# Up projection: GpSimd forms all four weight sums of a chunk, VectorE none

## The chip, the cores and the metric

The kernel is one program on one core of a Trainium2 chip. The metric is device time in microseconds: the median over runs, and beside it one profiled execution whose trace is read here. The engines are called by the profile's short names: PE (matmul), PEld (its weight loads), DVE (VectorE), ACT (ScalarE), POOL (GpSimd) and SP (which issues DMAs).

## The reference, cut to what matters

The whole computation is two layers of a first block (attention, state-space and gated branches, then a feed-forward part) and one layer of a second block (attention and a mixture of experts). The change is in the feed-forward part of the first block, which runs once in each of the two layers, in float32:

```
h = _rmsnorm(x, norm_ffn[l]) * (1 + sc_f) + sh_f
u = _causal_dwconv(h @ ffn_w_up[l], ffn_conv_w[l], ffn_conv_b[l])   # 256 tokens, 1024 -> 2 * 2816, 3 taps
...
x = x + g_f * ((jax.nn.silu(ua) * uv) @ ffn_w_down[l])              # ua, uv: the halves of u
```

## The kernel before, in words

The up projection `h @ ffn_w_up` is cut into 11 chunks per layer. Chunk `up{i}` holds 256 columns of the gate half and the 256 matching columns of the value half, all 1024 rows: 2 MB, loaded by two DMAs on SP into one of four ring slots. A slot is loaded again once the chunk four places ahead of it has been used. Load and release go by the semaphores `landed` and `acc_full`.

Each chunk is a 2 by 2 block product that takes seven block products in place of eight. `up_quarters` names the four quarters of the weights a11, a12, a21, a22 (each 128 partitions by 4 x 256 elements). b11, b12, b21, b22 are quarters of the normalised activations. Four sums of weights are needed per chunk: s1 = a21 + a22, s2 = s1 - a11, a21 <- a11 - a21 (in place) and s4 = a12 - s2. Before the change DVE forms the first three (`up_sums` L2252 and L2256, `up_difference` L2261) and POOL the last one (L1811). There is one buffer each for s1, s2 and s4. Four sums of activations (`tsum`) are formed once per layer.

PE's order is written out by hand. For chunk i it runs `up_middle(i)` (products with s2, with s1, with the new a21), then `up_first(i + 1)` (a11) and `up_next(i + 1)` (a12) of the following chunk, then `up_last(i)` (products with a22 and with s4): seven products of 8 matmuls of 128 columns, all at L1029. PE's waits are: for s2 and s1 a count of `s_ready` (3n + 2), for a21 the next count (3n + 3), for s4 both `s4_ready` and `fifth_out`. `fifth_out` is given by DVE's `up_add(i, 1, 1, 2)`, which takes the s1 product out of its PSUM region before the s4 product is accumulated on it. The end of the s4 product is `up_spent(i)`: it frees the ring slot, lets DVE take the last result (`up_add(i, 0, 1, 2)`, which frees the accumulator) and lets POOL overwrite s4.

Around this run the convolution and the gate of the chunk before. In iteration i, ACT makes the first tap of chunk i - 1 (`up_first_taps`, L1652, four instructions) once DVE has freed its accumulator; DVE adds the other two taps (`up_taps`, L2295, eight scalar_tensor_tensor instructions on SBUF, a `drain` after the fourth); ACT applies silu (L1666); DVE multiplies (`up_gate`, L2304). DVE's order in iteration i is written out: `up_taps(i - 1)`, `up_add(i, 1, 1, 2)`, `up_sums(i + 1)`, `up_take_second(i + 1)`, `up_difference(i + 1)`, `up_gate(i - 1)`, then the wait for `up_spent(i)` and `up_add(i, 0, 1, 2)`. `up_add` (L2310) reads one SBUF tile and one PSUM region; taps and gate read two SBUF tiles. ACT takes the other PSUM results by `up_copy` (L1392).

The sums of chunk 0 stand earlier on DVE: between the additions of `wo0` and of `wo1` to x (L1934), beside PE's `wo1` matmuls, before the norm that precedes the stage.

Of the kernel before, what the change touches and what calls it, by code (L numbers as in the profile page):

```python
# [9 lines left out]
ALU = mybir.AluOpType  # L10
# [211 lines left out]
def ring_table(chunks, first_slot, landed):  # L222

    where, total = {}, list(landed)
    for i, chunk in enumerate(chunks):
        s = (first_slot + i) % SLOTS
        total[s] += 16 * (2 if chunk[1] in TWO_DMAS else 1)
        where[chunk] = (s, total[s])
    return where, total
# [3 lines left out]
LAYER_RING, LAYER_LANDED = ring_table(CHUNKS, 0, [16] * SLOTS)  # L233
# [4 lines left out]
def program(nc, a, consts, put_rows, out):  # L238

    ctx = ExitStack()  # L240
    with ctx:
# [3 lines left out]
        def sem(name):  # L245
            return ctx.enter_context(nc.semaphore(name))
# [8 lines left out]
        def shaped(ap, *shape):  # L255

            if len(shape) == 1:
                return ap
            names = "abcd"[:len(shape)]
            return ap.rearrange(f"p ({' '.join(names)}) -> p {' '.join(names)}", **dict(zip(names, shape)))  # L260
# [37 lines left out]
        def view(offset, *shape):  # L298
            return shaped(area[:, offset:offset + int(np.prod(shape))], *shape)
# [40 lines left out]
        s1, s2, s4 = (view(10752 + 1024 * i, 4, 256) for i in range(3))  # L340
# [100 lines left out]
        landed = [sem(f"landed{s}") for s in range(SLOTS)]  # L441
# [29 lines left out]
        merged_b, merged = sem("merged_b"), sem("merged")  # L471
        u_tap, u_silu, act_ready = (sem(n) for n in ("u_tap", "u_silu", "act_ready"))
        s_ready, s4_ready, t_ready = (sem(n) for n in ("s_ready", "s4_ready", "t_ready"))
        up_second, up_fifth, first_out, main_out, fifth_out, u_done = (
            sem(n) for n in ("up_second", "up_fifth", "first_out", "main_out", "fifth_out", "u_done"))
# [21 lines left out]
        def up_quarters(slot):  # L497

            w = shaped(ring[:, slot, :], KT, 2, 256)
            return w[:, 0:4, 0], w[:, 4:8, 0], w[:, 0:4, 1], w[:, 4:8, 1]  # L500

        def up_spent(l, i):

            b = LU.buf[f"up{i}"]
            return acc_full[b], l * LU.per_full[b] + LU.full[f"up{i}"] + 5
# [154 lines left out]
        def _(pe):  # L660
# [53 lines left out]
            for l in range(DEPTH):  # L714
# [318 lines left out]
                def up_first(i):  # L1033

                    arrived(f"up{i}")
                    a11, _, _, _ = up_quarters(LAYER_RING[l, f"up{i}"][0])
                    open_acc(f"up{i}")
                    if i > 1:
                        pe.wait_ge(main_out, 3 * (11 * l + i - 1))
                    up_product(up_regions(i)[0], a11, b11, acc_full[LU.buf[f"up{i}"]], True, 2 * KT * l + KT if i == 0 else None)  # L1040

                def up_next(i):

                    _, a12, _, _ = up_quarters(LAYER_RING[l, f"up{i}"][0])
                    up_product(up_regions(i)[1], a12, b21, up_second, True, 2 * KT * l + KT + 4 if i == 0 else None)
# [751 lines left out]
        @block.gpsimd  # L1797
        def _(pool):
            pool.memset(ones, 1.0)
            pool.memset(tab, 0.0)  # L1800
            pool.memset(cwide, 0.0)
            pool.memset(epsc[:, 0:1], EPS)
            pool.memset(epsc[:, 1:2], 1.0).then_inc(fill, 1)
            for l in range(DEPTH):
                for i in range(11):
                    n = 11 * l + i
                    a12 = up_quarters(LAYER_RING[l, f"up{i}"][0])[1]
                    pool.wait_ge(s_ready, 3 * n + 2)
                    if n:
                        pool.wait_ge(*(up_spent(l, i - 1) if i else up_spent(l - 1, 10)))  # L1810
                    pool.tensor_tensor(s4, a12, s2, ALU.subtract).then_inc(s4_ready, 1)  # L1811
# [5 lines left out]
        def _(dve):  # L1817
            D_ = dve.drain
            tt, ts, stt = dve.tensor_tensor, dve.tensor_scalar, dve.scalar_tensor_tensor
# [85 lines left out]
            for l in range(DEPTH):  # L1905
                cc, rc = cols[:, l, :], rows[:, l, :]

                def full(use, piece):
                    b = LU.buf[use]
                    dve.wait_ge(acc_full[b], l * LU.per_full[b] + LU.full[use] + piece + 1)  # L1910
                    return acc[b]
# [6 lines left out]
                def free(use):  # L1918
                    return acc_free[LU.buf[use]], 1
# [12 lines left out]
                def add_to_x(src, j0, k0, gain):  # L1932
                    for j in range(2):
                        last = stt(xT[:, k0 + j, :], src[:, SEQ * (j0 + j):SEQ * (j0 + j) + SEQ], gain[:, k0 + j:k0 + j + 1],  # L1934
                                   xT[:, k0 + j, :], ALU.mult, ALU.add)
                    last.then_inc(x_new, 1)
# [175 lines left out]
                for c in range(4):  # L2112
                    dve.wait_ge(tap0, 16 * l + 4 * c + 4)
                    for k in (2, 1, 0):
                        d = 3 - k
                        for j in range(4):
                            f = 4 * c + j
# [124 lines left out]
                        ada(10)  # L2242
                ada(11)

                def up_sums(i):

                    slot, value = LAYER_RING[l, f"up{i}"]
                    dve.wait_ge(landed[slot], value)
                    a11, _, a21, a22 = up_quarters(slot)
                    if i:  # L2250
                        dve.wait_ge(up_fifth, 11 * l + i)
                    tt(s1, a21, a22, ALU.add).then_inc(s_ready, 1)  # L2252
                    D_()
                    if 11 * l + i:
                        dve.wait_ge(s4_ready, 11 * l + i)
                    tt(s2, s1, a11, ALU.subtract).then_inc(s_ready, 1)  # L2256

                def up_difference(i):

                    a11, _, a21, _ = up_quarters(LAYER_RING[l, f"up{i}"][0])  # L2260
                    tt(a21, a11, a21, ALU.subtract).then_inc(s_ready, 1)  # L2261

                for i in range(2):
                    for j in (0, 2):
                        add_to_x(full(f"wo{i}", j + 1), j, 4 * i + j, gmh)
                    D_().then_inc(*free(f"wo{i}"))
                    if i == 0:
                        up_sums(0)
                        up_difference(0)
                        tt(mod[:, 40:48], modr[:, 40:48], cc[:, V_ADA + 40:V_ADA + 48], ALU.add)  # L2270
                        D_()
                        stt(affn, mod[:, 32:40], 1.0, cc[:, V_NF:V_NF + KT], ALU.add, ALU.mult)
# [15 lines left out]
                def up_taps(i):  # L2288

                    dve.wait_ge(u_tap, 44 * l + 4 * i + 4)  # L2290
                    for k in (1, 0):
                        d = 2 - k
                        for j in range(4):
                            f = (0, FT)[j // 2] + 2 * i + j % 2
                            last = stt(u4[:, i % 2, j, d:], c4[:, i % 2, j, 0:SEQ - d],  # L2295
                                       cc[:, V_FW + 2 * FT * k + f:V_FW + 2 * FT * k + f + 1], u4[:, i % 2, j, d:], ALU.mult, ALU.add)
                        if k:
                            D_()
                    last.then_inc(u_done, 1)

                def up_gate(i):

                    dve.wait_ge(u_silu, 11 * l + i + 1)
                    tt(act[:, 2 * i:2 * i + 2, :].rearrange("p h n -> p (h n)"), sl[:, i % 2, :],  # L2304
                       u4[:, i % 2, 2:4, :].rearrange("p h n -> p (h n)"), ALU.mult).then_inc(act_ready, 1)

                def up_add(i, v, t, region):

                    part = c4[:, i % 2, 2 * v:2 * v + 2, P * t:P * t + P]
                    return tt(part, part, shaped(up_regions(i)[region], 2, P), ALU.add)  # L2310

                def up_take_second(i):

                    dve.wait_ge(first_out, 11 * l + i + 1)
                    dve.wait_ge(up_second, 11 * l + i + 1)
                    up_add(i, 0, 0, 1)

                up_take_second(0)
                for i in range(11):
                    n = 11 * l + i  # L2320
                    if i:
                        up_taps(i - 1)
                    dve.wait_ge(main_out, 3 * n + 2)
                    dve.wait_ge(up_fifth, n + 1)
                    up_add(i, 1, 1, 2).then_inc(fifth_out, 1)
                    if i < 10:
                        up_sums(i + 1)
                        up_take_second(i + 1)
                        up_difference(i + 1)
                    if i:  # L2330
                        up_gate(i - 1)
                    dve.wait_ge(*up_spent(l, i))
                    up_add(i, 0, 1, 2).then_inc(*free(f"up{i}"))
# [304 lines left out]
```

## Time and profile before

| what | value |
|---|---|
| median of 3 runs | 1886.16 us (1885.9 to 1890.07) |
| the profiled execution | 1884.9 us, of which its span 1881.9 us |
| PE busy | 1828.4 us, 97% of the span |
| DVE, ACT, POOL busy | 743.6 us (40%), 449.1 us (24%), 54.7 us (3%) |
| mean granted TensorE clock | 0.998 |

The span runs from the first to the last instruction; the other 3.0 us of the profiled execution lie around it. A busy share is an average over the whole span, so the rows below are read stage by stage. The up projection lies between 412 and 551 us in the first layer and between 1007 and 1146 us in the second.

### The profile page before, as it was taken

What the parts mean: (1) busy time and instruction counts of PE and PEld (TensorE: products, weight loads), DVE (VectorE), ACT (ScalarE), POOL (GpSimd) and SP (SyncE); (2) the same over time, 40 slices, a digit from 0 to 9 for tenths busy, and PEclk for the clock granted to TensorE, in tenths of its full rate; (3) what the DMA queues carried; (4) which work ended last, traced back from release to release, by engine and by line L of the source; (5) the groups of instructions that cost most, each with busy time, mean ns of one, the idle gap of its engine ahead of it and who ended that gap; (6) DMA issues with size and microseconds to landing.
All of it is one profiled execution on the core that took longest, in us unless ns stands there. A gap on an engine that the chain in (4) does not pass through costs nothing.

```text
span 1881.9 us, 23036 instructions
## 1 busy us (share of the span) xinstructions
PE 1828.4 (97%) x9790; PEld 1306.2 (69%) x9790; DVE 743.6 (40%) x1295; ACT 449.1 (24%) x974; POOL 54.7 (3%) x31
## 2 busy tenths in 40 slices
PE   6999999999999999999999999999999999999996
PEld 3487787889998658688789999856863444434432
DVE  5452267356662344237636663034241111111112
ACT  4253122213320254312202331014321111111112
POOL 0000000002110000000001220000000000000000
PEclk9999999999999999999999999999999999999999
DMA  9762364364446575237255544463349999999993
GB/s 387 278 214 100 134 229 148 115 224 158 158 178 257 205 252 172 96 134 268 90 180 178 180 167 153 146 223 126 143 158 428 428 427 427 427 427 428 428 428 125
DMA packets 137445, 443.43 MB, mean 236 GB/s; under 512 B 8832, under 2 KB 58240, under 8 KB 123520
## 3 DMA queue, kind: packets, MB, share of 16 engines
q1 hardware_dynamic: 134912, 438.26, 61.5%
q10 hardware_dynamic: 2432, 3.71, 0.5%
q8 instruction: 77, 1.26, 0.3%
q14 instruction: 24, 0.20, 0.0%
HBM read 440.12 MB, written 1.84 MB: 235 GB/s over the span
## 4 chain that ended last, share of the span: by engine, by line
PE 91%; DVE 4%; ACT 2%; DMA 1%; DVEq 1%; issue 1%; SPq 0%; PEldq 0%; ACTq 0%; PEld 0%
PE acc L733 20%; PE acc L1267 12%; PE acc L1029 10%; PE acc L743 8%; PE aux L1306 6%; PE acc L1096 4%; PE aux L1096 4%; PE acc L1254 3%; PE acc L1118 3%; PE aux L1029 2%; PE aux L664 2%; PE pmod L1029 2%; PE acc L1315 2%; PE aux L1315 2%; PE acc L1009 1%; DMA ring<-in_ada_first 1%
## 5 line engine op out<-in xcount | busy, mean ns | idle before, releaser
L733 PE MATMUL acc<-hT,ring 128*128 128x256 f32 x1280 | 282.8, 380 | 0.0
L733 PEld LDWEIGHTS acc<-hT,ring 128*128 128x128 f32 x1280 | 240.8, 190 | 38.0 <-issue 6.2
L1267 PE MATMUL acc<-ring,yT 128*64 128x512 f32 x512 | 169.2, 594 | 0.0
L743 PE MATMUL acc<-ring,hT 128*128 128x512 f32 (+1 forms) x352 | 148.6, 580 | 0.5 <-ACT hT L1465 0.5
L2573 DVE TENSOR_TENSOR xT<-xT,acc 128x1024 f32<-128x1024 f32 x17 | 20.8, 1221 | 290.6 <-PE acc L1315 290.6
L743 PEld LDWEIGHTS acc<-ring,hT 128*128 128x128 f32 x352 | 66.2, 190 | 76.3 <-issue 75.6
L1876 DVE SCALAR_TENSOR_TENSOR ring<-ring,cspread 128x1024 f32<-128x1024 f32 x80 | 93.2, 1221 | 60.5 <-DMA ring<-in_ada_rest 60.5
L1267 PE MATMUL acc<-area,yT 128*64 128x512 f32 x384 | 112.9, 594 | 0.0
L1267 PEld LDWEIGHTS acc<-ring,yT 128*64 128x64 f32 x512 | 52.4, 137 | 74.5 <-issue 74.5
L1392 ACT ACTIVATE area<-aux 128x512 f32<-128x512 f32 (+3 forms) x65 | 41.7, 676 | 236.3 <-PE aux L664 230.7
L2295 DVE SCALAR_TENSOR_TENSOR area<-gates,vectors,area 128x255 f32<-128x255 f32 (+1 forms) x176 | 73.3, 479 | 48.9 <-ACT area L1652 47.3
L1029 PE MATMUL acc<-zb,ring 128*128 128x128 f32 x704 | 85.9, 275 | 1.1 <-ACT gates L1392 1.1
L1306 PE MATMUL aux<-ring,area 128*64 128x512 f32 x256 | 85.0, 595 | 0.7 <-ACT area L1392 0.7
L1811 POOL TENSOR_TENSOR area<-ring,area 128x1024 f32<-128x1024 f32 x22 | 53.9, 2449 | 1083.5 <-DVE area L2256 840.7
L1029 PE MATMUL acc<-hT,ring 128*128 128x128 f32 x704 | 82.4, 275 | 1.0 <-ACT hT L1465 1.0
L1029 PEld LDWEIGHTS acc<-zb,ring 128*128 128x128 f32 x704 | 82.1, 192 | 1.5 <-issue 1.5
L1096 PE MATMUL acc<-area,ring 128*128 128x256 f32 x352 | 82.8, 379 | 0.0
L1096 PE MATMUL aux<-area,ring 128*128 128x256 f32 x352 | 82.8, 379 | 0.0
L1029 PEld LDWEIGHTS acc<-hT,ring 128*128 128x128 f32 x704 | 80.4, 192 | 1.8 <-issue 1.8
L1096 PEld LDWEIGHTS aux<-area,ring 128*128 128x128 f32 x352 | 66.9, 190 | 9.1
L1254 PEld LDWEIGHTS acc<-hT,zb 128*128 128x128 f32 x544 | 63.3, 192 | 14.0 <-issue 12.6
L1096 PEld LDWEIGHTS acc<-area,ring 128*128 128x128 f32 x352 | 66.7, 190 | 9.0
(417 smaller groups left out, 2626.6 us busy)
## 6 DMA issues: line engine op xcount, KB each, us to landing
ring<-in_w_in SPq DMA_DIRECT2D x34, 2048.0 KB, 9.8
ring<-in_ffn_w_up SPq DMA_DIRECT2D x44, 1024.0 KB, 7.7
ring<-in_ada_rest SPq DMA_DIRECT2D x20, 2048.0 KB, 8.0
ring<-in_w_up SPq DMA_DIRECT2D x17, 2048.0 KB, 18.9
ring<-in_w_down SPq DMA_DIRECT2D x17, 2048.0 KB, 18.4
ring<-in_w_gate SPq DMA_DIRECT2D x16, 2048.0 KB, 15.6
area<-in_w_up SPq DMA_DIRECT2D x12, 2048.0 KB, 19.2
area<-in_w_down SPq DMA_DIRECT2D x12, 2048.0 KB, 17.8
```

The source lines that it names most:

```text
L733: mm = pe.matmul(acc[LU.buf[use]][:, SEQ * j:SEQ * j + SEQ], w[:, k, c0:c0 + P], x[:, k, :], start=(k == 0), stop=(k == n - 1))
L743: mm = pe.matmul(acc[LU.buf[use]][:, at:at + width], x[:, k, P * t:P * t + P], w[:, k, :], start=(k == 0), stop=(k == n - 1))
L1029: mm = pe.matmul(dst[:, P * j:P * j + P], w[:, k, P * j:P * j + P], x[:, k, :], start=(opens and k == 0 and j == 0), stop=(k == 3), skip_g ...
L1096: mm = pe.matmul(dst, w[:, k - k0, P * f:P * f + P], act[:, k, :], start=(k == 0 and f % 2 == 0), stop=(k == FT - 1), skip_group_check=True)
L1118: mm = pe.matmul(acc[b][:, 512 * t:512 * t + width], hT[:, k, P * t:P * t + P], w[:, k, :], start=(k == 0), stop=(k == KT - 1))
L1254: mm = pe.matmul(acc[bank][:, P * k:P * k + P], h2t[:, t, P * k:P * k + P], pm[:, b, t].rearrange("p e c -> p (e c)"), start=(t == 0), sto ...
L1267: mm = pe.matmul(dst[CAP * e:CAP * e + CAP, :], xg[:, b, k, CAP * e:CAP * e + CAP], w[:, k, :], start=(k == 0), stop=(k == KT - 1))
L1306: mm = pe.matmul(aux[CAP * e:CAP * e + CAP, 512 * n:512 * n + 512], heT[:, k, CAP * e:CAP * e + CAP], w[:, k, 512 * n:512 * n + 512], star ...
L1315: mm = pe.matmul((acc[bank], aux)[t][:, 512 * n:512 * n + 512], pmT[:, b, P * t:P * t + P], ygs[:, 512 * n:512 * n + 512], start=True, sto ...
L1811: pool.tensor_tensor(s4, a12, s2, ALU.subtract).then_inc(s4_ready, 1)
L1876: last = stt(w[:, j, :], w[:, j, :], 1.0, cspread, ALU.mult, ALU.mult, accum_out=modr[:, 4 * i + j:4 * i + j + 1])
L2295: last = stt(u4[:, i % 2, j, d:], c4[:, i % 2, j, 0:SEQ - d], cc[:, V_FW + 2 * FT * k + f:V_FW + 2 * FT * k + f + 1], u4[:, i % 2, j, d:], ...
```

## The change

POOL now forms s1, s2 and the new a21 ahead of s4 in its loop. It waits for the weights, for the end of the s1 product of the chunk before (`up_fifth`; in chunk 0 for the first merged half, `merged`), and has a `drain` after s1 and one after a21. DVE's `up_sums` and `up_difference` are gone, the ones of chunk 0 too. PE's program and its waits are unchanged: `s_ready` is now counted up by POOL.

```diff
             for l in range(DEPTH):
                 for i in range(11):
                     n = 11 * l + i
-                    a12 = up_quarters(LAYER_RING[l, f"up{i}"][0])[1]
-                    pool.wait_ge(s_ready, 3 * n + 2)
+                    slot, value = LAYER_RING[l, f"up{i}"]
+                    a11, a12, a21, a22 = up_quarters(slot)
+                    pool.wait_ge(landed[slot], value)
+                    if i:
+                        pool.wait_ge(up_fifth, n)
+                    else:
+                        pool.wait_ge(merged, 2 * l + 1)
+                    pool.tensor_tensor(s1, a21, a22, ALU.add).then_inc(s_ready, 1)
+                    pool.drain()
+                    pool.tensor_tensor(s2, s1, a11, ALU.subtract).then_inc(s_ready, 1)
+                    pool.tensor_tensor(a21, a11, a21, ALU.subtract).then_inc(s_ready, 1)
+                    pool.drain()
                     if n:
                         pool.wait_ge(*(up_spent(l, i - 1) if i else up_spent(l - 1, 10)))
                     pool.tensor_tensor(s4, a12, s2, ALU.subtract).then_inc(s4_ready, 1)
...
-                def up_sums(i):
-
-                    slot, value = LAYER_RING[l, f"up{i}"]
-                    dve.wait_ge(landed[slot], value)
-                    a11, _, a21, a22 = up_quarters(slot)
-                    if i:
-                        dve.wait_ge(up_fifth, 11 * l + i)
-                    tt(s1, a21, a22, ALU.add).then_inc(s_ready, 1)
-                    D_()
-                    if 11 * l + i:
-                        dve.wait_ge(s4_ready, 11 * l + i)
-                    tt(s2, s1, a11, ALU.subtract).then_inc(s_ready, 1)
-
-                def up_difference(i):
-
-                    a11, _, a21, _ = up_quarters(LAYER_RING[l, f"up{i}"][0])
-                    tt(a21, a11, a21, ALU.subtract).then_inc(s_ready, 1)
-
                 for i in range(2):
                     for j in (0, 2):
                         add_to_x(full(f"wo{i}", j + 1), j, 4 * i + j, gmh)
                     D_().then_inc(*free(f"wo{i}"))
                     if i == 0:
-                        up_sums(0)
-                        up_difference(0)
                         tt(mod[:, 40:48], modr[:, 40:48], cc[:, V_ADA + 40:V_ADA + 48], ALU.add)
...
                     up_add(i, 1, 1, 2).then_inc(fifth_out, 1)
                     if i < 10:
-                        up_sums(i + 1)
                         up_take_second(i + 1)
-                        up_difference(i + 1)
                     if i:
                         up_gate(i - 1)
```

## Rows read from the trace of the kernel before

**Rows 1.** The page: span, then busy us, share and instructions of an engine.

```profile
span 1881.9 us, 23036 instructions
PE 1828.4 (97%) x9790; PEld 1306.2 (69%) x9790; DVE 743.6 (40%) x1295; ACT 449.1 (24%) x974; POOL 54.7 (3%) x31
```

**Rows 2.** Waits of PE, whole span: waiter <- releaser: us, times, longest.

```profile
PE aux L678 <- ACT area L1403: 9.0, 1, 9.0
...
PE acc L1029 <- ACT gates L1392: 1.1, 2, 0.6
...
PE acc L1029 <- ACT hT L1465: 1.0, 2, 0.5
```

**Rows 3.** Windows of chunks 1 to 9, both layers: length, busy per engine, PEclk, DMA.

```profile
428.42:541.00 112.58, 112.58 (x1010) 112.58 (x1009) 77.45 (x136) 38.40 (x82) 21.32 (x9) 1.00 0.51 169
...
1023.65:1136.20 112.55, 112.55 (x1010) 112.55 (x1010) 77.44 (x135) 38.37 (x82) 21.30 (x9) 1.00 0.51 169
```

**Rows 4.** Chain that ended last, chunk 3 of layer 0: start, us, what.

```profile
453.40 1.79 PE acc L1029 x16
455.18 1.79 PE pmod L1029 x16
456.97 7.15 PE acc L1029 x64
464.12 1.79 PE pmod L1029 x16
```

**Rows 5.** Timeline of the same chunk: start, us, engine, line, out<-in, count [idle before].

```profile
453.43 0.42 DVE L2310 TENSOR_TENSOR gates<-gates,aux 128x256 f32<-128x256 f32 x1 [1.35 <-PE aux L1029]
453.54 2.37 POOL L1811 TENSOR_TENSOR area<-ring,area 128x1024 f32<-128x1024 f32 x1 [10.14 <-PE aux L1029]
453.89 2.08 ACT L1652 ACTIVATE area<-gates,vectors 128x256 f32<-128x256 f32 x4 [1.86 <-DVE gates L2310]
...
456.01 3.40 DVE L2295 SCALAR_TENSOR_TENSOR area<-gates,vectors,area 128x255 f32<-128x255 f32 x8 [2.15 <-ACT area L1652]
...
459.33 0.42 DVE L2310 TENSOR_TENSOR gates<-gates,pmod 128x256 f32<-128x256 f32 x1
459.45 0.63 ACT L1666 ACTIVATE area<-area 128x512 f32<-128x512 f32 x1 [0.27 <-DVE area L2295]
459.66 1.22 DVE L2252 TENSOR_TENSOR area<-ring 128x1024 f32<-128x1024 f32 x1
...
460.97 1.22 DVE L2256 TENSOR_TENSOR area<-area,ring 128x1024 f32<-128x1024 f32 x1
...
462.78 1.22 DVE L2261 TENSOR_TENSOR ring<-ring 128x1024 f32<-128x1024 f32 x1
...
463.91 0.69 DVE L2304 TENSOR_TENSOR area<-area 128x512 f32<-128x512 f32 x1
```

**Rows 6.** Timeline where POOL and DVE first overlap, chunk 0 of layer 0.

```profile
394.77 1.22 DVE L2261 TENSOR_TENSOR ring<-ring 128x1024 f32<-128x1024 f32 x1
394.93 3.27 POOL L1811 TENSOR_TENSOR area<-ring,area 128x1024 f32<-128x1024 f32 x1 [393.63 <-DVE area L2256]
395.90 2.32 DVE L2270 TENSOR_TENSOR mod<-modr,vectors 128x8 f32<-128x8 f32 x1
...
398.30 0.17 DVE L2272 SCALAR_TENSOR_TENSOR affn<-mod,vectors 128x8 f32<-128x8 f32 x1
```

**Rows 7.** Line L2270, both layers: ns min/median/max, first and last start, forms.

```profile
L2270 DVE TENSOR_TENSOR mod<-modr,vectors x2: 2318/2318/2318, 395.9 to 991.5; 128x8 f32<-128x8 f32 x2
```

**Rows 8.** Chain that ended last, chunk 10 of layer 0.

```profile
546.34 0.39 ACT gates L1392
546.73 0.14 issue
```

**Rows 9.** Timeline ahead of the stage, layer 0: load of chunk 0, additions of `wo1`.

```profile
378.51 1.47 SPq L582 DMA_DIRECT2D ring<-in_ffn_w_up  x1
...
398.38 0.87 DVE L1934 SCALAR_TENSOR_TENSOR xT<-acc,gmh,xT 128x256 f32<-128x256 f32 x2
...
405.11 0.88 DVE L1934 SCALAR_TENSOR_TENSOR xT<-acc,gmh,xT 128x256 f32<-128x256 f32 x2 [5.85 <-PE acc L733]
```

## The prediction

> **What bounds the kernel now.** I read the page first: PE is busy 97% of the span [rows 1], so the question is where PE waits. The list of PE's waits is short [rows 2]: its longest entry is 9.0 us, once, at L678, outside this stage. For L1029, which is the up projection, no entry has DVE or POOL as releaser; the largest is 1.1 us on ACT. Then the stage itself: in chunks 1 to 9 PE is busy for all of 112.58 us and of 112.55 us [rows 3], and the chain that ended last is PE alone, product after product [rows 4]. One product is 1.787 us (7.15 us for four), seven make the chunk's period of 12.51 us (the stretch of 112.58 over 9). POOL has 21.3 us of work there and DVE 77.5 [rows 3]: both look half empty or emptier. The stage ends where PE ends, and DVE's sums cost it nothing.
>
> **What is removed.** Three DVE sums of 1.22 us per chunk [rows 5] times 22 chunks, 81 us of DVE. No wait of PE is ended by them [rows 2], so they are worth 0. Those of chunk 0 lie before the additions of `wo1`; the last of these waits 5.85 us for PE [rows 9], so time freed there only lengthens that wait: 0 as well. PE's gap before the a22 product of chunk 10 (0.39 us of ACT and 0.14 us of release [rows 8]) depends on ACT's copy and stays.
>
> **What is added, by length alone.** POOL gets three more sums of the shape of its present one, 128x1024 out of ring and `area`: 2.37 us each [rows 5], against 1.22 on DVE. Put t = 0 at the end of a chunk's s4 product (453.40 in rows 4). Two products later, at 3.57, `up_fifth` comes; POOL starts 0.11 us after a release [rows 4, 5], so s1 would run 3.68 to 6.05, s2 to 8.5, a21 to 10.9. PE wants s2 at 12.51 and a21 at 16.08; s4 still runs right after t = 12.51 and is wanted one product before the end of the next chunk. Behind POOL's new wait for `up_fifth` only these sums are queued, and 9.5 us fit in 12.51. By length alone: 0. The added `drain`s I take at 0.1 us, the start after a release; their bound comes below.
>
> **What is added, by the port.** Now look at who runs beside POOL. Before, s4 occupies 0.11 to 2.48 of each chunk, and DVE's taps start at 2.58 [rows 5]: they never meet. The only DVE work under s4 is an addition out of PSUM, 0.42 us, and neither is longer than elsewhere. But in chunk 0 they do meet [rows 6]. POOL asks at 394.93 while DVE's L2261 (two SBUF inputs) runs to 395.99; POOL needs 3.27 us in place of 2.37 and ends at 398.20. DVE's next instruction, of 8 elements per partition, takes 2.32 us and ends at 398.22, while its neighbour of the same size takes 0.17. It is the same in the second layer, 2318 ns both times [rows 7]. So a POOL sum and a DVE instruction with two SBUF inputs don't run together: each is held for the whole of the other. And a waiting POOL gets in ahead of DVE's next instruction, although that one is already there. POOL's turn after a wait costs 398.20 - 395.99 = 2.21 us.
>
> After the change POOL's sums fall into the taps (2.58 to 5.98), and PE's `fifth_out` stands behind the taps in DVE's order. With one turn each, taps at 3.40 / 8 = 0.42 us:
> - taps 1 to 3 from 2.58 to 3.83; s1 has asked at 3.68 and runs 3.83 to 6.04;
> - tap 4 to 6.46; s2 (0.1 after s1) to 8.67; tap 5 to 9.09; a21 to 11.30;
> - taps 6 to 8 to 12.55; the addition that gives `fifth_out` 0.42, to 12.97; release of PE 0.14 [rows 8], to 13.11.
>
> PE has reached this wait at 10.72 (six products): it idles 2.39 us, in a place where it never waited, and the s4 product ends at 14.90. All else is in time: silu 0.63 to 13.3, ACT's copy 0.39 and DVE's addition 0.42 to about 14.1, gate 0.69 to 14.8, just before t = 14.90. The next chunk starts from the same state, so it repeats. The stall needs taps and sums in one chunk: chunks 1 to 9 (chunk 0 has no taps, chunk 10 no further sums), in two layers: 18 x 2.39 = 43.0 us.
>
> **The price of a turn.** With 2.37 (the undisturbed row) in place of 2.21 a chunk waits 0.48 more: 18 x 2.87 = 51.7. With 2.06 (POOL letting go 0.17 before DVE's small instruction ends, 398.05 [rows 6]) it is 0.45 less: 18 x 1.94 = 34.9. I take 2.21, as it is the row of a sum that waited its turn. Nobody's row shows POOL's `drain`; with one tap let through per gap, or two, the sum is the same, because all three sums still come before tap 8. Only a gap of 1.7 us (four taps) would put the third sum behind the taps and the cost near 0; DVE's own drained pair, L2252 to L2256, has 460.97 - 459.66 - 1.22 = 0.09 us [rows 5].
>
> A rule of the Trainium skill bears on what the rows leave open. No row shows a scalar_tensor_tensor, which the taps are, beside POOL; the held one was a tensor_tensor. The Trainium skill (SBUF — State Buffer, Who interferes with whom) states that any DVE instruction with two SBUF inputs contends with a GpSimd instruction that reads SBUF, whoever is first holding the port for the whole instruction; by that rule the taps are held, and the 43.0 stands. The same page (A bandwidth-pool intuition that's wrong) gives about 115 ns from one side's end to the other's start; an estimate from it, three hand-overs to POOL in each of 18 chunks, would add 6.2 us.
>
> **At the start of a layer** POOL now forms four sums of chunk 0 once its weights have landed: loads issued by about 380 [rows 9], so some 9.5 us from about 388 to 398 beside `wo1`. The additions to x read one SBUF tile and PSUM and are not held; the small L2270 and L2272 can each wait one turn of 2.21, before an addition that in any case ended at 399.25, 5.85 us before the next was due [rows 9]. Price 0; if that cover were gone, 4.4 us per layer.
>
> **Sum.** 1884.9 of the profiled execution + 43.0 = 1927.9. The median of the runs is 1.3 above that execution, so 1929 us. The forecast's own range: 34.9 to 51.7 gives 1920 to 1938, with the smaller terms left open 1915 to 1945.
>
> **Rivals.**
> 1. Not slower: the taps are not held, as only tensor_tensor was seen held. Then just the gate meets a sum (a21, to 10.9), starts about 1.5 us later than its 9.4, and still ends before 12.51. PE never waits: 1886. For it: no row shows a held tap. Against it: the taps read two SBUF tiles like the instructions of rows 6. Chance 0.10, with 0.02 of it for a small gain that I can't place.
> 2. DVE keeps the port through its run of taps, or POOL's `drain` is long. Then s1 runs after 5.98, s2 to 10.6, a21 to 12.9: the gate waits, the last addition comes some 0.4 late, and a chunk gains at most about 0.4: 18 x 0.4 = 7, 1886 to 1893. Against it: twice POOL came ahead of DVE's next instruction [rows 6, 7]. Chance 0.08, half of it within 0.3%.
> 3. Sharing costs more than turns: every sum takes the 3.27 us of rows 6, even after its wait. Then 3 x 1.06 more per chunk, 18 x 5.57 = 100, 1986; at half of it, 1957. Against it: L2261's remaining 1.06 us accounts for the whole of that row. Chance 0.06.
>
> **How the numbers follow.** The forecast has 0.76. About 0.3%, 5.7 us, is what a measurement of this kernel can tell from no change. Slower: 0.76 + 0.06 + 0.04 = 0.86; same: 0.08 + 0.04 = 0.12; faster 0.02. The range 1900 to 1950 holds nearly all of the forecast's case and a share of the third rival and of a longer `drain`, some 8 in 10.
>
> **What the trace after would show.** PE's waits get an entry, L1029 released by DVE's L2310 addition, 18 times, about 2.3 us each, 41 in all. The stretch of chunks 1 to 9 grows from 112.6 to about 134 us per layer, the mean of an L2295 tap from 0.48 to about (176 x 0.48 + 54 x 2.21) / 176 = 1.16 us, and in each chunk three taps take over 2 us and five do not. POOL's first sum starts within 0.3 us of `up_fifth`. Everything outside the stage keeps its length, and the clock stays at 1.00. No held taps, or a wait of PE for `s_ready` in place of `fifth_out`, would prove the mechanism wrong; held taps without a stall, the place.

## The result

The changed kernel takes 1931.71 us (median of 4 runs, 1926.06 to 1936.57) against 1886.03 before (now 4 runs, 1884.12 to 1890.07): ratio 1.0235, 95% interval 1.0214 to 1.0255. The forecast was 1929 us, with a range of 1900 to 1950. Its profiled execution took 1926.06 us, with a span of 1924.2: 42.3 more than before.

The page after, span and busy us by engine (before: [rows 1]):

```profile
span 1924.2 us, 23039 instructions
PE 1845.8 (96%) x9790; PEld 1320.2 (69%) x9790; DVE 772.7 (40%) x1229; ACT 445.4 (23%) x974; POOL 211.4 (11%) x97
```

DVE has 66 instructions less and is busy 29 us *longer*. That is the first sign: 81 us of sums are gone, and what is left has grown by 110.

PE's waits for DVE in this stage, as in [rows 2] (line numbers behind the diff have moved: the addition L2310 is now L2300, the taps L2295 are L2285):

```profile
PE pmod L1029 <- DVE gates L2300: 19.1, 10, 1.9
PE aux L1029 <- DVE gates L2300: 7.9, 5, 1.9
```

The up projection, which never waited for DVE, now does so 15 times, 27.0 us in all, for the addition that gives `fifth_out`. The windows of chunks 1 to 9 in both layers (length, busy per engine, then PEclk, DMA share and GB/s; before: [rows 3]):

```profile
429.86:563.38 133.52, 119.29 (x1010) 118.00 (x1009) 100.47 (x108) 36.72 (x82) 86.53 (x37) 0.96 0.43 142
1046.07:1177.88 131.81, 119.08 (x1010) 117.95 (x1010) 99.10 (x108) 36.95 (x82) 86.86 (x37) 0.96 0.43 144
```

Together 265.3 us in place of 225.1: 40.2 of the 42.3 arose in these 18 chunks. One chunk in order of time, to be laid beside [rows 5] (t = 0 is the release at 444.50):

```profile
444.50 0.42 DVE L2300 TENSOR_TENSOR gates<-gates,pmod 128x256 f32<-128x256 f32 x1 [0.55 <-PE pmod L1029]
...
447.06 9.55 DVE L2285 SCALAR_TENSOR_TENSOR area<-gates,vectors,area 128x255 f32<-128x255 f32 x8 [2.14 <-ACT area L1652]
...
448.18 2.37 POOL L1814 TENSOR_TENSOR area<-ring 128x1024 f32<-128x1024 f32 x1 [1.28 <-PE aux L1029]
...
450.71 2.36 POOL L1816 TENSOR_TENSOR area<-area,ring 128x1024 f32<-128x1024 f32 x1 [0.16 <-issue]
453.02 2.52 POOL L1817 TENSOR_TENSOR ring<-ring 128x1024 f32<-128x1024 f32 x1
...
456.54 0.41 DVE L2300 TENSOR_TENSOR gates<-gates,aux 128x256 f32<-128x256 f32 x1
...
457.10 2.02 PE L1029 MATMUL aux<-hT,area 128*128 128x128 f32 x16 [1.91 <-DVE gates L2300]
...
459.15 0.42 DVE L2300 TENSOR_TENSOR gates<-gates,aux 128x256 f32<-128x256 f32 x1 [0.55 <-PE aux L1029]
```

The eight taps start where they did (t = 2.56) and take 9.55 us in place of 3.40. POOL's three sums (L1814, L1816 and L1817) run in the same stretch and are hardly longer than alone. PE stands idle for 1.91 us before the s4 product, and the next release comes at 14.65, not at 12.51. Cut into single taps, the held ones of the same chunk are the fourth, fifth and sixth:

```profile
448.26 2.57 DVE L2285 SCALAR_TENSOR_TENSOR area<-gates,vectors,area 128x255 f32<-128x255 f32 x1
450.90 2.44 DVE L2285 SCALAR_TENSOR_TENSOR area<-gates,vectors,area 128x254 f32<-128x254 f32 x1
453.27 2.56 DVE L2285 SCALAR_TENSOR_TENSOR area<-gates,vectors,area 128x254 f32<-128x254 f32 x1
```

Each of them spans one POOL sum, as the small instruction did in [rows 6].

### The profile page after: what moved, and what is told of

Same layout as the page of the kernel before. It is cut to its first block, busy times and chain, and to the rows that moved or that the text cites. A ratio compares the mean times of both kernels' runs of the same rounds, so it can differ in the third digit from the quotient of the medians.

```text
span 1924.2 us, 23039 instructions
## 1 busy us (share of the span) xinstructions
PE 1845.8 (96%) x9790; PEld 1320.2 (69%) x9790; DVE 772.7 (40%) x1229; ACT 445.4 (23%) x974; POOL 211.4 (11%) x97
## 4 chain that ended last, share of the span: by engine, by line
PE 81%; DVE 8%; issue 4%; ACT 4%; DMA 1%; DVEq 1%; SPq 0%; PEldq 0%; ACTq 0%; PEld 0%
PE acc L733 20%; PE acc L1267 12%; PE acc L743 8%; PE aux L1306 6%; PE acc L1096 4%; PE aux L1096 4%; DVE area L2285 4%; PE acc L1029 3%; PE acc L1254 3%; PE acc L1118 3%; PE aux L664 2%; PE aux L1029 2%; PE acc L1315 2%; ACT area L1652 2%; PE aux L1315 2%
## 5 line engine op out<-in xcount | busy, mean ns | idle before, releaser
L2285 DVE SCALAR_TENSOR_TENSOR area<-gates,vectors,area 128x255 f32<-128x255 f32 (+1 forms) x176 | 178.6, 1076 | 48.8 <-ACT area L1652 47.2
L1814 POOL TENSOR_TENSOR area<-ring 128x1024 f32<-128x1024 f32 x22 | 52.9, 2404 | 903.5 <-DMA ring<-in_ffn_w_up 834.5
```

The source lines that it names most:

```text
L1814: pool.tensor_tensor(s1, a21, a22, ALU.add).then_inc(s_ready, 1)
```

## The experiments

All times stand against runs of the kernel before on the same chip (medians of 1885.94 to 1887.6 us); ratios are to it.

**The taps out of PSUM.** The test of the mechanism: everything on POOL stays, only the taps lose one SBUF input.

```diff
+        u4p = shaped(aux, 4, SEQ)
+        taps_of = lambda i: u4p if i < 10 else u4[:, i % 2]
...
-                            last = stt(u4[:, i % 2, j, d:], c4[:, i % 2, j, 0:SEQ - d],
+                            last = stt(taps_of(i)[:, j, d:], c4[:, i % 2, j, 0:SEQ - d],
```

The third operand, ACT's first tap, silu and gate use `taps_of` likewise.

> The changed kernel, but chunks 0 to 9 keep the tile that the taps are added up in (u4) in a free PSUM region instead of SBUF: taps and gate are the same instructions with one SBUF and one PSUM input. POOL's four sums are untouched. Theory (a POOL sum and a DVE instruction with two SBUF inputs hold each other): nothing is held any more, eight taps take 3.4 us again, PE has no wait for DVE's L2300 addition, 1886 us (1882 to 1892). Rival A (POOL's sums slow DVE or PE in whatever way, by SBUF traffic or by being late): the taps stay near 9.5 us per chunk, 1925 to 1937. Rival B (the clock drops alone cost it): they come from the stall, so it can't be told apart by the time, but then the clock stays 1.00.

Measured: 1884.46 us, ratio 0.9988 (0.9976 to 0.9999). The whole loss is gone. In its trace, one chunk:

```profile
444.05 3.39 DVE L2287 SCALAR_TENSOR_TENSOR aux<-gates,vectors,aux 128x255 f32<-128x255 f32 x8 [2.11 <-ACT aux L1654]
...
445.20 2.35 POOL L1816 TENSOR_TENSOR area<-ring 128x1024 f32<-128x1024 f32 x1 [1.27 <-PE aux L1031]
```

s1 runs from 445.20 to 447.55 in the middle of the taps, and eight taps still take 3.39 us. So neither POOL's slowness nor the three more sums on it cost anything; what cost was that the taps took both inputs out of SBUF while POOL's sums ran. Input and output of the taps moved together here, so this run alone does not say which of the two frees them. [rows 5] speak for the input: DVE's addition L2310 writes to SBUF too, but reads only one tile there, and it takes 0.42 us beside POOL's s4 as well as elsewhere.

**One sum early, two sums early.** POOL forms s1 and s4 (DVE s2 and a21), or s1, s2 and s4 (DVE a21); DVE's part stands after its taps. The first of the two:

```diff
                     pool.tensor_tensor(s1, a21, a22, ALU.add).then_inc(s_ready, 1)
-                    pool.drain()
-                    pool.tensor_tensor(s2, s1, a11, ALU.subtract).then_inc(s_ready, 1)
-                    pool.tensor_tensor(a21, a11, a21, ALU.subtract).then_inc(s_ready, 1)
-                    pool.drain()
+                    pool.wait_ge(s_ready, 3 * n + 2)
...
                     if i < 10:
+                        up_sums(i + 1)
                         up_take_second(i + 1)
+                        up_difference(i + 1)
```

Here `up_sums` (for chunk 0 too) waits for POOL's s1 and forms s2 alone. The second keeps POOL's s2 and leaves only `up_difference` on DVE.

> Part of the change alone: POOL forms s1 and s4, DVE forms s2 and a21 after its taps as before. One POOL sum falls into the taps. Theory (turns of 2.2 to 2.4 us, PE reaches its wait for fifth_out 4.3 us after the undisturbed addition): the taps end about 2.3 us later, the addition at about 8.7 of the chunk, PE wants it at 10.7, so no wait: 1886 us (1883 to 1890). Rival (each POOL sum beside the taps costs a like share, a third of 45 us): 1901.

> POOL forms s1, s2 and s4, DVE only a21, after its taps. Two POOL sums fall into the taps. Theory: taps end about 4.7 us later than undisturbed, the addition comes at 10.7 to 11.0 of the chunk, release of PE 0.14 later, where PE wants it at 10.72: a wait of 0 to 0.4 us per chunk, 1886 to 1894 us. Rival (a like share per sum, two thirds of 45 us): 1916.

Measured: 1886.53 us, ratio 0.9988 (0.9977 to 0.9998), for one sum; 1899.89 us, ratio 1.0054 (1.0031 to 1.0077), for two. The first turn is free, as expected: the eight taps take 5.50 us and end inside PE's slack. So the rival of equal shares falls.

```profile
443.48 5.50 DVE L2297 SCALAR_TENSOR_TENSOR area<-gates,vectors,area 128x255 f32<-128x255 f32 x8 [2.15 <-ACT area L1652]
```

For two sums the wait was as expected, but the time was not. PE's waits for this line:

```profile
PE pmod L1029 <- DVE gates L2306: 2.7, 8, 0.3
PE aux L1029 <- DVE gates L2306: 2.7, 8, 0.3
```

and in its timeline:

```profile
444.02 1.95 PE L1029 MATMUL acc<-zb,area 128*128 128x128 f32 x16
444.12 0.69 DVE L2300 TENSOR_TENSOR area<-area 128x512 f32<-128x512 f32 x1
...
444.73 0.41 DVE L2306 TENSOR_TENSOR gates<-gates,pmod 128x256 f32<-128x256 f32 x1
...
447.16 0.36 ACT L1392 ACTIVATE gates<-acc 128x256 f32<-128x256 f32 x1
...
455.38 2.02 PE L1029 MATMUL aux<-hT,area 128*128 128x128 f32 x16 [0.33 <-DVE gates L2306]
...
457.24 1.95 PE L1029 MATMUL acc<-zb,area 128*128 128x128 f32 x16
```

PE waits 0.33 us per chunk (5.4 in 16 times), within the 0 to 0.4 expected, but chunks take 13.22 us (457.24 - 444.02 between two s2 products), 0.71 more. What I had left out: with taps and a21 both in its loop, DVE reaches its last addition only at 444.73, behind the gate, 0.71 us after PE's next product has started (444.02); in the changed kernel it is 0.20 (444.50 against 444.30). ACT's first taps and its next copy follow 0.5 us later, and with them DVE's taps. A wait also costs more than the idle time that the profile shows for it: in an unbroken stream a product starts 0.16 us before the profile has the one ahead of it ended, so 0.33 us of idle is a start 0.49 us late, and the next product then starts 1.86 us on, not 1.79. The rest of the 0.71 us, some 0.15, PE loses at its a21 product, behind ACT's late copy (447.16). That the order on DVE is the cause is read from these rows; no run tries another order.

**PE kept busy in the stall.** Dummy matmuls into an unused PSUM region, to take the clock out of the sum. First eight, then four:

```diff
+                    if 0 < i < 10:
+                        keep_busy(8, aux[:, 0:256])
                     pe.wait_ge(s4_ready, n + 1)
                     pe.wait_ge(fifth_out, n + 1)
```

> The changed kernel, with eight matmuls of 256 columns into an unused PSUM region (1.7 us) just before PE's wait for fifth_out in chunks 1 to 9, so that PE is busy in most of the 1.9 us stall; their result is used nowhere. Theory (the stall itself is DVE's held taps, and on top PE's granted clock falls to half for some 4 us a few times after stalls): the stall stays, chunks of 14.4 to 14.7 us, but the clock stays at 1.00: 1920 to 1928 us, with less scatter. Rival (the clock has nothing to do with the stall): the drops to 0.5 stay, 1930 to 1937. Rival (PE's own arrival sets the time): 18 x 1.7 us more than the changed kernel, 1960.

Measured: 1949.35 us, ratio 1.0315 (1.0291 to 1.0339). My expectation mis-sized the filling: one such call is two matmul instructions in the trace, and eight calls took 3.62 us, longer than the stall. PE's own arrival set the time. No drop of the clock was left inside the stage.

> The same as the kernel with PE kept busy, with four of these matmuls in place of eight. One of them takes two passes, so four are 1.8 us (the eight were 3.6 and so longer than the stall). Theory: PE is busy for most of the 1.9 us, still waits for L2300 some 0.1 to 0.3 us, chunks stay at 14.4 to 14.7 us, the granted clock stays at 1.00 in the stage as it did with eight: 1921 to 1927 us, that is 3 to 8 below the changed kernel. Rival (the clock drops are most of the loss): 1905 or less.

Measured with four: 1924.89 us, ratio 1.0208 (1.0183 to 1.0233). PE's wait for DVE shrinks to 0.2 us per chunk (3.3 in 18 times), the chunks take 14.65 us as before, and chunks 1 to 9 of the first layer run at full clock:

```profile
428.55:560.45 131.90, 130.27 (x1083) 125.52 (x1081) 101.26 (x109) 36.38 (x82) 86.22 (x37) 1.00 0.44 144
```

PE is busy in nearly all of it, and no chunk gets shorter than 14.65 us: DVE sets the pace, not PE. A busy share of 99% hides the whole stall here. What the full clock is worth is measured in the last experiment.

**The sums behind the taps.** Same work on the same engines, another order at the port.

```diff
                         pool.wait_ge(up_fifth, n)
+                        if i > 1:
+                            pool.wait_ge(u_done, n - 1)
```

> The changed kernel, but POOL's s1 waits for the end of the taps of the chunk before (u_done) too, so that its three sums come behind the taps and not among them. Theory (only the order at the port matters): the addition that gives fifth_out comes at 6.3 of the chunk again, PE has no wait for it in the first chunks. POOL's chain (9.6 us) and the taps (3.4) can now not overlap at all, 13.0 to 13.4 us per chunk against PE's 12.51; the sums start with some 4 us in hand, so the loss comes in the last chunks of a layer: 1888 to 1901 us. Rival (four sums on POOL cost 45 us wherever they stand): 1931.

Measured: 1894.73 us, ratio 1.0041 (1.0029 to 1.0054): four fifths of the loss go with one wait more on POOL. What is left is what was expected, PE now waits for s2:

```profile
PE acc L1029 <- POOL area L1818: 5.3, 13, 0.6
```

**`fifth_out` between the taps.** DVE takes the fifth region after four taps instead of after eight.

```diff
                         if k:
                             D_()
+                            if between:
+                                between()
...
-                        up_taps(i - 1)
+                        up_taps(i - 1, take_fifth)
```

> The changed kernel, but DVE makes the addition that gives fifth_out after the first four taps instead of after all eight. Theory: PE no longer waits for fifth_out, but the taps still end some 6 us late, and silu and ACT's copy that gives first_out stand behind them; PE then waits for first_out (ACT, L1392) ahead of the s2 product, and the accumulator comes free late: 1925 to 1945 us, with another releaser in the list of PE's waits. Rival (fifth_out is the only thing that the held taps delay): 1886 to 1890.

Measured: 1931.84 us, ratio 1.0239 (1.0221 to 1.0257). The wait changes its name and stays:

```profile
PE acc L1029 <- ACT gates L1392: 37.6, 38, 1.6
```

So `fifth_out` was only the first to be late. ACT's silu and copy stand behind the same held taps.

**POOL busy, but only writing.** The kernel before, plus POOL work that reads no SBUF.

```diff
+                    if i:
+                        pool.wait_ge(up_fifth, n)
+                        for _ in range(10):
+                            pool.memset(area[:, 13824:14336], 0.0)
+                            pool.drain()
+                        pool.drain()
```

> The kernel before, with ten POOL memsets of 512 elements added to each chunk from up_fifth on, some 7 us beside the taps and DVE's own sums: POOL is as busy as in the changed kernel but reads no SBUF. They write a part of area that nothing reads. Theory (a DVE instruction with two SBUF inputs meets POOL's reads): the taps keep their 3.4 us, 1886 us. Rival (any POOL instruction holds it): each memset that meets a tap, a sum or the gate holds it for up to 0.6 us, taps of 5 us or more, and PE begins to wait: 1890 to 1930.

Measured: 1886.52 us, ratio 1.0003 (0.9992 to 1.0014). Each chunk has ten memsets of 0.525 us; some four of them fall beside the taps, most of the others beside DVE's own sums, which stay at 1.22 to 1.23 us. The taps have their old length:

```profile
446.12 1.81 POOL L1811 MEMSET area<- 128x512 f32 x3 [1.12 <-PE aux L1029]
...
L2301 DVE SCALAR_TENSOR_TENSOR area<-gates,vectors,area 128x255 f32<-128x255 f32 x88 | 36.7, 480 | 47.2 <-ACT area L1652 47.2
L2301 DVE SCALAR_TENSOR_TENSOR area<-gates,vectors,area 128x254 f32<-128x254 f32 x88 | 36.6, 479 | 1.6
```

The first row is from the timeline, beside taps that run from 445.09 to 448.50. POOL's being busy, or its writing, holds nobody; it is its reading.

**The changed kernel and the half-filled one on one chip.** No new edit, to price the clock.

> The changed kernel once more, beside the next one on the same chip: 1926 to 1937 us, with some drops of the granted clock to half after stalls in the stage.

> The kernel with four filling matmuls per chunk again, beside the changed one. If the clock drops in the stage cost something, it is 2 to 8 us faster than the changed kernel of this call; if PE only comes later to a wait that DVE ends, within 2 us of it.

Measured: 1934.18 us, ratio 1.0261 (1.0243 to 1.0278), and 1924.34, ratio 1.0208 (1.0191 to 1.0225). Some 10 us lie between them, more than the 2 to 8 expected. Most of it lies in the stage. These windows reach from the first to the last product of the up projection, layer by layer, first of the changed kernel, then of the half-filled one:

```profile
414.19:576.51 162.32, 146.40 (x1231) 144.79 (x1232) 112.48 (x132) 44.84 (x102) 95.66 (x40) 0.96 0.39 131
1033.39:1194.62 161.23, 146.44 (x1233) 144.99 (x1234) 111.18 (x132) 44.96 (x102) 95.79 (x40) 0.96 0.39 132
...
412.09:569.76 157.67, 155.46 (x1304) 150.55 (x1305) 111.89 (x132) 44.61 (x102) 95.53 (x40) 1.00 0.41 135
1026.63:1184.61 157.98, 155.73 (x1305) 150.83 (x1306) 111.95 (x132) 44.62 (x102) 95.56 (x40) 1.00 0.40 135
```

That is 323.6 us against 315.7: 7.9 of the 11.6 us between the spans of the two profiled executions (1931.2 and 1919.6). In the changed kernel the clock falls eight times in these windows, in the other not once. The remaining 3.7 us lie ahead of the first window (2.1) and behind the last (1.6); their cause was not tried. The half-filled kernel is 38.4 us slower than the kernel before (1885.94): as much as the stall alone makes, 18 x 2.14 = 38.5.

## Why the prediction was right, step by step

**What bounds.** PE without a wait, DVE's sums worth 0: right. With one of the three sums moved to POOL, or with all of them there and no contention, the time is that of before.

**Length alone.** 2.37 us sums, 9.5 us per chunk, cost 0: right, by the taps out of PSUM.

**The port.** s1 asked at t = 3.68, as worked out (448.18 - 444.50). One tap came between two sums, as worked out. Three taps took over 2 us in 15 of the 18 chunks; in the other three it was two (see the clock). POOL's `drain` took 0.16 us between s1 and s2, where 0.1 was taken. s1's start to a21's end was 7.36 us (448.18 to 455.54), where the schedule had 3.83 to 11.30, 7.47.

**The stall.** Forecast 2.39 us and a chunk of 14.90; measured 1.91 us of idle and 14.65. Two terms were off, against each other. A tap that has waited overlaps with the ends of the sums on both sides (the sixth ends 0.29 us after a21, at 11.33, where 11.72 was worked out), so the addition started at 12.04, not at 12.55. And the s4 product takes 2.05 us from its start to its release (457.10 to 459.15), where 1.79 was counted. 1.79 us is the spacing of products in an unbroken stream; from its start to its release the same product took 1.99 us already in the kernel before:

```profile
463.95 1.95 PE L1029 MATMUL pmod<-hT,area 128*128 128x128 f32 x16
...
465.94 0.42 DVE L2310 TENSOR_TENSOR gates<-gates,pmod 128x256 f32<-128x256 f32 x1 [1.34 <-PE pmod L1029]
```

In a stream the last 0.20 us of it lie under the next product (which starts at 465.74), and after a stall they are paid. 18 x (14.65 - 12.51) = 38.5 of the 43.0.

**The clock.** "The clock stays at 1.00" was wrong. After some of the stalls it fell, as here: PE had idled from 469.8 to 471.75, and in the window that follows the mean granted clock was 0.60, that is mostly the lower level, 1.2 GHz:

```profile
471.80:475.60 3.80, 3.80 (x21) 3.80 (x22) 1.44 (x3) 1.01 (x4) 0.74 (x1) 0.60 0.00 0
...
459.15:474.80 15.65, 13.74 (x114) 13.58 (x113) 11.25 (x12) 3.90 (x9) 9.57 (x4) 0.93 0.42 135
535.04:548.77 13.73, 13.73 (x114) 13.73 (x114) 10.11 (x13) 4.12 (x9) 9.73 (x4) 0.91 0.44 155
```

The second row is the chunk in which that drop lies, 1.0 us longer than 14.65. The third is a chunk that begins at the lower clock and has no stall, 0.9 us shorter. Its taps and its first sum show why:

```profile
537.64 7.62 DVE L2285 SCALAR_TENSOR_TENSOR area<-gates,vectors,area 128x255 f32<-128x255 f32 x8 [2.14 <-ACT area L1652]
...
539.95 2.53 POOL L1814 TENSOR_TENSOR area<-ring 128x1024 f32<-128x1024 f32 x1 [2.47 <-PE aux L1029]
```

PE's slower products release s1 only at t = 4.91 (539.95 - 535.04), while the taps start at 2.60 as ever. So the third sum falls behind the last tap, only two taps are held, and `fifth_out` comes before PE wants it. There are three such chunks, and that is why 15 waits (27.0 us) were seen where 18 (41 us) were forecast. In this execution the drops add 265.3 - 18 x 14.65 = 1.6 us to the 18 chunks.

The near hit of the total is in part luck. In this execution the 42.3 us are 38.5 of stall, 1.6 of clock in these chunks and some 2 outside them (PE's first product of the stage already starts 1.44 later than before). So the stall was forecast 4.5 us too long, and the drops, forecast at nothing, filled the gap. This execution is the fastest of the four, 5.7 us below their median; in the last experiment full clock in the stage comes with a median 10 us lower.

**Chunk 0.** Price 0, right: L2270 (now L2260) waited, 1.36 us in place of 2.32, and the addition of `wo1` behind it still waited 4.28 us for PE.

**The rivals.** That taps are not held, or that DVE's run keeps the port, is refuted by the three long taps. That sharing costs more than turns is refuted by the sums, which took 2.34 to 2.61 us in all 66 cases, nowhere near 3.27.

The rule of the Trainium skill (SBUF — State Buffer, Who interferes with whom) that filled the gap in the rows holds here for scalar_tensor_tensor, and so does its exception for a GpSimd instruction that only writes: taps of 480 ns beside memsets, 2.4 to 2.6 us beside sums. The 115 ns of its other section (A bandwidth-pool intuition that's wrong) were measured there on a DMA whose descriptors GpSimd could not write during a DVE copy. For these sums no such hand-over is to be seen: the sum that asked while a tap still ran took 2.37 us, and beside taps out of PSUM it takes 2.35.

## What to carry to other kernels

Before work is moved to an engine that looks idle, look at which operands both engines read: here a DVE instruction with two SBUF inputs waited for all of a POOL sum that reads SBUF, and a run of short instructions did not stay together: three taps of 0.48 us waited for three sums of 2.4 us. Such a turn costs nothing until the slack of the consumer is gone, so count turns against that slack; one turn was free here, two cost 0.5% (with a21 left on DVE), three 2.4%. Where such work must stand side by side, give the short side a PSUM operand, or let the long side start behind it.

## What the runs showed that was not expected

- A wait of PE costs more than its idle time in the profile: 1.91 us of idle made a chunk 2.14 us longer. Of the 0.23 us, 0.16 are the overlap of two products that falls away; at its restart PE loses only some 0.07 us (the next product starts 1.86 us on, in place of 1.79), at full clock.
- The granted clock fell to the lower level three times in each layer of the profiled execution, each time after an idle stretch of 1.9 us. With PE filled in the stall it did not fall once in the stage, and neither did it with `fifth_out` between the taps, where PE waits 37.6 us in stretches of at most 1.6 us.
- What a drop costs in a stage that DVE paces varies. It made its own chunk 0.4 to 1.0 us longer, and the chunk behind it either 0.2 to 0.3 us longer or, where the third sum fell behind the taps, 0.9 to 1.0 us shorter. Six drops added 1.6 us to the 18 chunks in the first profiled execution of the changed kernel, eight added 5.7 us in that of the last experiment (135.35 + 134.03 - 18 x 14.65).
